# Moving the sample tile one place later in a fused decoder-layer kernel, with its state loads and the per-layer product reordered

**Profiler page.** The page is one execution under the profiler, slowest core; times in us unless marked ns, Lnnn a source line. Parts: engine busy times, 40 slices in busy tenths (PEclk is TensorE's granted clock), DMA queues, the critical chain, the costliest instruction groups (busy, mean ns, idle before and its releaser), DMA issues.

```text
span 436.8 us, 8241 instructions; the slowest of 8 cores (426.9 to 436.8 us)
## 1 busy us (share of the span) xinstructions
PE 392.1 (90%) x2308; PEld 192.0 (44%) x2308; DVE 309.2 (71%) x667; ACT 211.0 (48%) x314; POOL 221.4 (51%) x315
## 2 busy tenths in 40 slices
PE   2797887689989999998958999999999999999985
PEld 2343444345444444443424444444444444444532
DVE  0367799766786476766763778887778786868757
ACT  2635876659433453545331353535353536363633
POOL 0745165773550739493923518182736464646510
PEclk9899999999999999999996999999999999999998
DMA  7999988997315793849393293746574546311202
GB/s 182 309 319 294 321 257 209 294 298 259 127 59 175 202 191 89 179 101 177 84 179 89 71 275 113 255 121 241 122 252 121 182 120 183 72 62 26 72 2 98
DMA packets 60077, 74.05 MB, mean 170 GB/s; under 512 B 32512, under 2 KB 39680, under 8 KB 60032
## 3 DMA queue, kind: packets, MB, share of 16 engines
q1 hardware_dynamic: 57728, 71.42, 56.7%
q0 software_dynamic: 2304, 2.10, 3.8%
HBM read 54.75 MB, written 13.63 MB: 157 GB/s over the span
## 4 chain that ended last, share of the span: by engine, by line
PE 52%; DMA 21%; DVE 9%; issue 7%; POOL 6%; ACT 3%; SPq 2%; DVEq 0%; POOLq 0%; ACTq 0%
PE ps_z L576 23%; PE ps_g L714 10%; DMA s_stage<-w_in 9%; PE ps_g L690 8%; DMA s_stage<-st 3%; DMA s_xst<-w_in 3%; PE ps_g L726 2%; DMA s_stage<-w_out 2%; DMA s_xt<-s_qk 2%; DVE s_ba L1402 2%; PE ps_g L654 1%; DVE s_x L1405 1%; DMA s_pst<-pT 1%; POOL s_stat L1692 1%; PE ps_g L958 1%
## 5 line engine op out<-in xcount | busy, mean ns | idle before, releaser
L576 PE MATMUL ps_z<-s_win,s_xt 128*128 128x512 bf16 x672 | 154.7, 382 | 0.5 <-ACT s_ba L1095 0.5
L576 PEld LDWEIGHTS ps_z<-s_win,s_xt 128*128 128x128 bf16 x672 | 64.3, 98 | 73.5 <-issue 3.3
L690 PE MATMUL ps_g<-s_wout,s_xt 128*128 128x512 bf16 x240 | 55.0, 379 | 0.7 <-DVE s_ba L1402 0.7
L714 PE MATMUL ps_g<-s_wgate,s_xt 128*128 128x512 bf16 x208 | 47.0, 379 | 4.0 <-DMA s_xt<-s_qk 2.9
L1095 ACT ACTIVATE s_ba<-ps_g 128x1024 f32<-128x1024 f32 x14 | 14.4, 1025 | 71.3 <-PE ps_g L714 68.4
L1690 POOL TENSOR_TENSOR s_stat<-s_stat 128x4 f32<-128x4 f32 x17 | 4.1, 240 | 80.9 <-DVE s_stat L1367 80.9
L550 PE MATMUL ps_z<-s_win,s_xt 128*128 128x512 bf16 x128 | 31.7, 393 | 6.6 <-ACT s_tmp L1044 3.0
L1380 DVE TENSOR_SCALAR s_tmp<-ps_g,s_stat 128x128 f32<-128x128 f32 x64 | 21.9, 404 | 18.9 <-POOL s_stat L1692 18.9
L690 PEld LDWEIGHTS ps_g<-s_wout,s_xt 128*128 128x128 bf16 x240 | 22.4, 98 | 27.4 <-issue 1.1
L714 PEld LDWEIGHTS ps_g<-s_wgate,s_xt 128*128 128x128 bf16 x208 | 20.0, 98 | 29.0 <-issue 6.0
L1085 ACT ACTIVATE s_xt<-ps_g 128x1024 bf16<-128x1024 f32 x14 | 14.4, 1025 | 35.9 <-PE ps_g L690 35.9
(11 more groups left out here) (219 smaller groups left out, 769.7 us busy)
## 6 DMA issues: line engine op xcount, KB each, us to landing
s_stage<-w_in SPq DMA_DIRECT2D x17, 512.0 KB, 12.0
s_x<-x SPq DMA_DIRECT2D x16, 512.0 KB, 7.4
yp<-s_x SPq DMA_DIRECT2D x14, 512.0 KB, 3.2
s_xst<-xT SPq DMA_DIRECT2D x13, 512.0 KB, 6.2
s_ba<-w_in SPq DMA_DIRECT2D x7, 512.0 KB, 12.0
s_ba<-w_out SPq DMA_DIRECT2D x6, 512.0 KB, 6.2
s_stage<-st SPq DMA_DIRECT2D x10, 256.0 KB, 5.2
ss_out<-s_stage SPq DMA_DIRECT2D x10, 256.0 KB, 2.4
```

The costliest lines, as they stand in the source:

```text
L576: m = e.matmul(out=Z[n % 2], lhsT=T[p].A[:, k, :], rhs=win[:, k, nb * 512:(nb + 1) * 512], start=(k == 0), stop=(k == 7))
L690: m = e.matmul(out=bank, lhsT=c.A[:, k, :], rhs=wout[:, k, n * 512:(n + 1) * 512], start=(k == 0), stop=(k == 7))
L714: m = e.matmul(out=pair[:, n * 512:(n + 1) * 512], lhsT=c.A[:, k, :], rhs=wgate[:, k, n * 512:(n + 1) * 512], start=(k == 0), stop=(k == 7))
```

**Starting point.**

| | before |
|---|---|
| measured time, median of 3 (range) | 438.37 us (437.63 to 440.2) |
| the profiled execution's own time | 438.35 us |
| span in the profile, slowest core (core 3) | 436.8 us |
| spans of cores 0 to 7 | 430.4, 426.9, 433.1, 436.8, 428.8, 432.8, 431.0, 435.1 us |
| busy: PE, DVE, ACT, POOL | 90%, 71%, 48%, 51% |
| idle of PE before `q_states`, for a state (L632), cores 0 to 7 | 3.5, 3.7, 4.8, 6.5, 4.1, 5.0, 3.5, 3.7 us |
| granted clock of PE on core 3, 199 to 221, 221 to 247, 247 to 276 us | 1.00, 0.87, 1.00 |
| DMA rate on core 3, 0 to 89, 89 to 137, 137 to 437 us | about 270, 180, 114 to 203 GB/s |

**Computes.**

```python
h = rms_norm(x, norm_pre); z = h @ w_in                  # 1024 -> 3584: su sv sg q k v rg
v = layer_norm(gelu(sv)); a_out = silu(sg) * gelu(su) * (tril(w_s) @ v + b)   # spatial product
q, k = rotary(rq), rotary(rk) / sqrt(128)
o, s_final = retention(q, k, rv, s0)   # S_t = g S_{t-1} + k_t^T v_t ; o_t = q_t S_t ; s0 = 0 for the prompt
b_out = silu(rg) * group_norm(o)
x = x + rms_norm([a_out, b_out] @ w_out, norm_post)
x = x + sigmoid(x @ w_ple_gate) * (p @ w_ple_proj)       # gate product, per-layer ("ple") product
```

**Modification.** The sample's tile moves from place 8 to place 9. The loads of its states, `q_state(b)`, move: eight of them (0 to 7) now stand in the head, between the `rstd2` and `pT` of the first tiles; two stand in step 6, three in step 7 and three in step 8, each after `rstd2` and ahead of `grs`. The clearing of `QVM` stays in step 6 (it was `SPOS - 2`, it is `SPOS - 3`). On VectorE `vm()` goes from after `mixa` of the next step to the end of the sample's step. On TensorE each loop step now does ple first, then one half of the gate product, the spatial product, and the other half.

```diff
-SPOS = 8
+SPOS = 9
...
-                gate(w, PAIR_A)
+                e.wait_ge(sem["S"], 1 + max(T[i].t for i in range(p) if not T[i].sample))
+                ple(w, PAIR_B)
+                gate_half(w, G[0], 0)
                 e.wait_ge(sem["ot"], u + 1)
                 sgu(u, G[4])
-                ple(w, PAIR_B)
+                gate_half(w, G[1], 1)
                 z(p, "v")
...
                 mixa(u, G[4])
-                if u == SPOS:
-                    vm()
                 yg(w, PAIR_B)
...
                 gn(p, G[4])
+                if T[p].sample:
+                    vm()
                 if p < LAST - 1:
...
             rstd2(0)
+            e.wait_ge(sem["castD"], CAST_D[PI["gate", 4]])
+            e.wait_ge(sem["castA"], CAST_A[PI["gate", 7]])
+            q_state(0)
+            q_state(1)
+            q_state(2)
             pT(2)
             rstd2(1)
+            q_state(3)
+            q_state(7)
             pT(3)
             rstd2(2)
             pT(4)
+            e.wait_ge(sem["castD"], CAST_D[PI["wss", 0]])
+            q_state(4)
+            q_state(5)
             rstd2(3)
+            q_state(6)
             xTc(5)
...
-                if T[p].sample:
-                    for b in range(12, 16):
-                        q_state(b)
                 vh(p)
-
-                if p == SPOS - 3:
-                    for b in range(5):
-                        q_state(b)
-                if p == SPOS - 2:
-                    for b in range(5, 8):
-                        q_state(b)
-                if p == SPOS - 1:
-                    e.wait_ge(d_y[4], 16)
-                    for b in range(8, 12):
-                        q_state(b)
                 lnrs(p)
                 rstd2(u)
-                if p == SPOS - 2:
+                if p == SPOS - 3:
 
                     e.wait_ge(sem["ple"], 10)
                     for bb in range(4):
                         m = e.memset(QVM[bb], 0.0)
                     m.then_inc(sem["qmz"], 1)
+                    e.wait_ge(d_y[4], 16)
+                    for b in range(8, 10):
+                        q_state(b)
+                if p == SPOS - 2:
+
+                    e.wait_ge(sem["gate"], 10)
+                    for b in range(10, 13):
+                        q_state(b)
+                if p == SPOS - 1:
+                    for b in range(13, 16):
+                        q_state(b)
                 grs(p)
```

More of the change, by code:

```diff
@@ L698, in x1tr, with gate_half @@
                 m.then_inc(sem["x1tr"], 1)
-            def gate(p, pair):
+            def gate_half(p, bank, n):
                 c = T[p]
@@ L705, in gate @@
                     e.wait_ge(sem["x1Ta"], x1_n(p) + 1)
[L706 to L716, removed]
+                for k in range(8):
+                    if p == 0 and n == 0:
+                        i = PI["gate", k]
+                        if "D" in PIECES[i][3]:
+                            e.wait_ge(sem["castD"], CAST_D[i])
+                        else:
+                            e.wait_ge(sem["castA"], CAST_A[i])
+                    m = e.matmul(out=bank, lhsT=c.A[:, k, :], rhs=wgate[:, k, n * 512:(n + 1) * 512], start=(k == 0), stop=(k == 7))
+                m.then_inc(sem["gate"], 1)
+            def gate(p, pair):
+                gate_half(p, pair[:, 0:512], 0)
+                gate_half(p, pair[:, 512:1024], 1)
             def ple(p, pair):
```

**Outcome.** Faster: a run takes 1.1% less time than it did.

The kernel takes 432.53 us (median of 4, 431.22 to 433.35) against 439.28 us for the kernel before (median of 4, 437.63 to 482.79), measured beside it. The ratio is 0.9886, 95% interval 0.9845 to 0.9927, so it is faster by 1.1%. A second comparison on another occasion gave 433.31 us against 439.08 us, ratio 0.9848 (0.9774 to 0.9921). The medians count every execution, while the ratios leave out the disturbed ones (a lower granted clock on half of the chip, or a time far above the fastest, as 482.79 us is), so a ratio sizes a difference better than two medians do.

A forecast was written before the change was run, and what follows sets the result against it. TensorE, busy for 90% of the span, was taken as the bound; 8 + 2.5 - 2.5 gave 8 us less on the profiled core. The second slowest core, about 5 us less from 435.1, set about 431.5 us, range 427.5 to 435.5.

The forecast's parts named there:

- largest term: Sample's place, profiled core: the 6.5 us wait for a state and about 1.5 us of lower clock behind it vanish, 8 us.
- two smaller ones: Gate products' waits for transposed tiles, 2.5 us less; against it, a delay in the head of 2.5 us.
- state wait: TensorE's wait in the sample's place for a state not landed: 6.5 us on the profiled core, taken as gone.
- The place: Sample's place: loads start earlier and are used one place later, 20 us or more; no separate gain given.
- The gate waits: Gate products waited 2.9 us for transposed tiles in four places; factor first and per-layer products win 2.5 us.
- filler: Per-layer products (0.9 us) fill what is left of the gate products' wait for transposed tiles.
- halving of the gate product: In the gate product: moves its end by some 1 us, which the steady places have room for.
- The head: In the head: three loads ahead of GpSimd's p-buffer copy, load issue and shared transfer engines delay the first gate product 2.5 us.
- The core that counts: Whole kernel: the second slowest core has about 5 us to win from 435.1 us and becomes the one that counts.

**Why the prediction was right, and which terms were off.**

The forecast was 431.5 us with a range of 427.5 to 435.5, and the kernel takes 432.5 us, 1.1% less than before. Its largest term was right in size and cause. Of the two smaller ones, one had the wrong cause and the other was too small, and that the total came so close is in part luck.

**The main cause is the state wait.** Before, TensorE stood idle in the sample's step for 3.5 to 6.5 us on the eight cores, mean 4.4 us, since the last four states were asked for too late: on core 3 they were issued from 216.0 us, and TensorE stood ready for them from 224.4 us and idle until 230.9 us. With only these four loads put back into the sample's step of the changed kernel, the wait came back (2.3 to 5.6 us) and the kernel took 440.0 us, as slow as before (ratio 0.9995, 0.9945 to 1.0046). The forecast of 6.5 us of wait and 1.5 us of slow clock on core 3 was right: in that place the wait of 6.52 us is gone, the 24 projection products behind it take 5.34 us instead of 6.80, and the 32 state products 1.07 us instead of 1.89, in sum 8.8 us where I forecast 8.

**The place.** Moving the sample's tile one place later, with its loads moved along and nothing else changed, gave 439.1 us, ratio 0.9995. I had put no price on the place by itself, rightly. Whether the early loads need the later place is open, as no run left the tile at place 8 with them.

**The gate waits: the cause that I named was the wrong one.** Behind the head, TensorE's gate products wait now and then for the transpose of their tile. I forecast 2.5 us less on core 3, from two things: GpSimd computes the normalisation factor of the tile ahead of the state loads and no longer behind four of them (2.26 us), and the ple product (the per-layer product, 0.9 us) fills what wait is left. The waits fell from 3.7 to 2.0 us on core 3 (1.7 us), and from 2.8 to 1.4 us as a mean. The factor going first won only about 0.4 us in the place that I had read, since its input came late by itself; the transpose behind it took 5.0 us before and 5.6 us after, and made the gate product wait both times (1.91 and 1.18 us). As a mean over the cores, 1.0 of the 1.4 us is the wait of step 6, which stood behind five state loads of step 5. It went when these loads moved into the head, and came back (0.9 us) when five loads were put into step 5 again. With the sample's tile and its loads one place later and nothing else changed, it moved on to step 7 with them (2.3 us). I had given that no price.

The new order of TensorE (ple product first, gate product in halves around the spatial product) was worth more than a filler. Put alone into the kernel before, it gave 436.6 us, ratio 0.9946 (0.9913 to 0.9979). With the old order put back into the changed kernel, gate waits rose to 4.7 us on average and recurred in six or seven steps on four of the cores. So in these executions the new order also guards steps in which a late transpose would make TensorE wait again and again, which the rows of the kernel before did not show. I expected the halving of the gate product to move only its end, at no cost; no run tests it apart from the ple product's move.

**The head was undersized.** The head is the stretch in which the first tiles are worked while weights are loaded. I forecast 2.5 us for eight state loads in it. Its end moved by 3.4 us as a mean (135.9 to 139.3 us), and by 9 us on core 1. On core 3 it moved by only 1.9 us, but that was luck: core 3 reached its first output product 2.4 us earlier than in the profile before, ahead of all state loads, and from there to the end of the head it took 4.3 us more. The mechanism was the forecast one: three loads stand ahead of GpSimd's copy that frees the buffer of p, the input of the per-layer product, and the transfer of the next p tile then takes 7.04 us instead of 4.58. What the sum lacked is the clock: behind its wait of 3.33 us (1.11 before) the first gate product ran partly at 1.2 GHz, and its 16 products took 5.03 us instead of 3.61. I had charged that price to the old wait and not to the new one. With the eight loads taken out of the head and issued in steps 5 and 6, the head ended at 136.1 us, the products ran at 3.61 us, and the kernel took 433.2 us; the loop behind had become 3.5 us longer, mostly by late transposes. So these loads cost about as much in those steps as in the head.

**The core that counts.** I forecast 8 us less on core 3 and about 5 us less on core 7, which would then be the slowest. Core 3's span fell by 9.2 us and core 7's by 7.1 us. Core 2 became the slowest, at 430.4 us, since its head ended 6.4 us later than before and it had the longest gate waits of all (3.1 us). In the four executions of the changed kernel the slowest core was 2, 1, 1 and 6, so one core could not be forecast to be the one that counts. That the total came so close is in part luck: cores 3 and 7 gained more than forecast, and a core that the forecast did not look at ended where I had put core 7, at about 430 us.

As a mean over the cores, the loop and the end gained 8.2 us and the head gave back 3.4 us. Of the 8.2 us, 4.4 are the state wait, about 1.3 the slow clock behind it (from start to start of the next work, the state products took 1.56 us before and 1.00 after; the 24 products took 6.05 and 5.34, as means) and 1.4 the gate waits; about 1 us is not assigned.

**What to carry to other kernels.**

Where a busy engine waits once for the last of a group of transfers, count from their issue to their use: early loads of the first twelve gained nothing while the last four were late. When work is moved into an idle gap of an engine, look at which buffer the next instruction of that engine frees, and price the new wait with the slow clock that may follow it, as you price the old one. An instruction that stands behind loads is not held up by them if its input comes later still: look at both before you price the move. And when a load is moved out of one stage, look for what it crowds in the other: two placements here cost the same 3 us.

**What the runs showed of the hardware that was not expected.**

A load issued by GpSimd looks cheap on its own row and lands much later. The state loads took 0.57 to 0.60 us each at the median as instructions, but 6.4, 8.9 and 13.1 us to landing (least, median, most) in the kernel before on core 3, and 3.1, 5.4 and 7.2 us when they are spread out. The Trainium skill says in "Perfetto Trace Analysis", section "Per-engine timelines", that for such a load the profiler's end is the writing of the last descriptor and not the arrival of the data. The rows here agree: 2.26 us of issue for four loads on core 3, and the product that needed the last one waited until 13.1 us after its issue.

In one execution of one kernel (the changed one) the end of the head lay between 135.5 and 143.0 us on the eight cores, although all do the same work; before the change it lay between 133.9 and 138.1 us. The late cores are those on which one small transfer was slow, that of the p tile issued at 112 to 114 us: 4.3 and 4.7 us on the two cores whose heads ended at 135.5 and 135.7 us, 6.7 to 7.5 us on the five that ended at 139.2 to 141.1 us, and 8.7 us on the one that ended at 143.0 us. Why it is slow on some cores and not on others is open.
